# A two-layer encoder trunk on eight cores: the last pick of layer 0 added by VectorE, x added in PSUM, the first gather alone, the key product in halves

### What does this kernel compute?

```python
for l in range(2):
    x = x + mixer[l](rmsnorm(x, norm_mix[l]))
    h = rmsnorm(x, norm_ffn[l])
    q = (h @ w_q[l]).reshape(tokens, 8, 2, 128)
    s = einsum('phcd,hckd->phck', q, keys[l])            # 2 x 128 scores for a head
    sv, si = top_k(s, 16)
    cand = sv[:, :, 0, :, None] + sv[:, :, 1, None, :]   # 256 candidates
    top_s, pos = top_k(cand, 16)
    experts = take(si[:, :, 0, :, None] * 128 + si[:, :, 1, None, :], pos)
    act = gelu(einsum('phkd,pd->phk', u[l][experts], h))
    x = x + einsum('phk,phkd->pd', softmax(top_s) * act, v[l][experts])
return rmsnorm(x, norm_final)
```

### What does the change do?

Five things are changed. The last pick of layer 0 has no diagonal and no product: VectorE multiplies its v by the gate and adds PSUM, writing x. For that, x is added in PSUM by products with the identity in the middle of the picks, in both layers, and at the end of layer 1 ScalarE and VectorE read PSUM. The index of layer 0's first pick is written from the two lists' first entries, ahead of the other seven of its half, and gathered on its own. The key product's first four chunks wait for the first half of h alone. A root of one column takes two instructions a Newton step where it had three, with one more ahead. TensorE also makes 8 and 6 transposes with no use of their result ahead of the last pick of layers 0 and 1, and the late weight blocks wait for pick 125 to be used.

```diff
-def index_events(l, r):
-    return sum(ROUNDS[:l]) + l + r
+EARLY_EVENTS = [2, 1]
+def index_events(l):
+    return sum(ROUNDS[:l]) + sum(EARLY_EVENTS[:l])
+def used_events(i):
+    return i + 1 if i < PICKS[0] - 1 else i
+LAST_PICK = PICKS[0] - 1
+RESIDUAL_AT = [PICKS[0] // 2, PICKS[1] // 2]
+WARM = [8, 6]
...
 # SyncE: the rest of layer 1's weight blocks are loaded behind this wait
-            sp.wait_ge(pick_used, PICKS[0] - 3)
+            sp.wait_ge(pick_used, used_events(LAST_PICK - 2))
...
 # GpSimd, the gathers
-                    pool.wait_ge(idx_ready, index_events(l, r) + (1 if r == 0 else 2))
+                    pool.wait_ge(idx_ready, index_events(l) + (1 if r == 0 else EARLY_EVENTS[l] + r + 1))
+                        if r == l == 0 and k == 1:
+                            pool.wait_ge(idx_ready, index_events(l) + 2)
...
 # ScalarE, picks_gates
-                    link(act.activation(gates[:, k:k + 1], gates[:, k:k + 1], ACT.Copy, scale=weight[:, k:k + 1]))
+                    ins = act.activation(gates[:, k:k + 1], gates[:, k:k + 1], ACT.Copy, scale=weight[:, k:k + 1])
+                    if i == LAST_PICK:
+                        ins.then_inc(last_gate, 1)
+                        continue
+                    link(ins)
...
 # ScalarE, the end of layer 1
-            act.wait_ge(x_new, 3)
+            act.wait_ge(pick_used, used_events(sum(PICKS) - 1))
             act.wait_ge(sq_done, SQUARES[4])
-            act.activation(square[:, 0:PART], x_part, ACT.Square, accum_out=sums[:, 4, 0:1]).then_inc(sq_done, 1)
+            act.activation(square[:, 0:PART], ps_lg[:, 0, 0:PART], ACT.Square, accum_out=sums[:, 4, 0:1]).then_inc(sq_done, 1)
...
 # VectorE, inverse_root
+                half = ms[rows, 7:8]
+                if count == 1:
+                    mark(dve.tensor_scalar(half, squares, -0.5 / over, -0.5 * EPS, ALU.mult, ALU.add))
                 link(dve.tensor_scalar(m, squares, 1.0 / over, EPS, ALU.mult, ALU.add))
                 link(dve.tensor_scalar(r.bitcast(U32), m.bitcast(U32), -0.5, float(0x5F3759DF), ALU.mult, ALU.add))
                 for step in range(3):
-                    link(dve.tensor_tensor(t, r, r, ALU.mult))
-                    link(dve.scalar_tensor_tensor(out=t, in0=t, scalar=-0.5, in1=m, op0=ALU.mult, op1=ALU.mult))
+                    if count == 1:
+                        link(dve.scalar_tensor_tensor(out=t, in0=r, scalar=half, in1=r, op0=ALU.mult, op1=ALU.mult))
+                    else:
+                        (the two instructions of before)
...
 # VectorE, routed_half: the index of pick 0 of layer 0, ahead of the others
+                known = 0
+                if l == 0:
+                    known = 1
+                    dve.scalar_tensor_tensor(out=idx[:, 0:1], in0=si[:, 0, 0:1], scalar=float(KEYS), in1=si[:, 1, 0:1], op0=ALU.mult,
+                                             op1=ALU.add).then_inc(idx_ready, 1)
...
 # VectorE, the end of peer(l)
                 if l:
-                    dve.wait_ge(x_part_ready, COPIES)
-                    dve.wait_ge(pick_used, first_pick(l) + PICKS[l])
-                    dve.tensor_tensor(x_part, x_part, ps_lg[:, 0, 0:PART], ALU.add).then_inc(x_new, 1)
                     return
+                dve.wait_ge(last_gate, 1)
                 for half in range(2):
                     if half == 0:
-                        dve.wait_ge(sum_done, l + 1)
+                        dve.wait_ge(sum_done, 1)
                     else:
-                        dve.wait_ge(pick_used, first_pick(l) + PICKS[l])
-                    to = xo[:, half * COLS:(half + 1) * COLS]
-                    dve.tensor_tensor(to, to, ps_lg[:, half, :], ALU.add).then_inc(x_new, 1)
+                        dve.wait_ge(pick_used, used_events(LAST_PICK - 1))
+                    cols = slice(half * COLS, (half + 1) * COLS)
+                    dve.scalar_tensor_tensor(out=xo[:, cols], in0=slot(LAST_PICK)[1][:, cols], scalar=gates[:, LAST_PICK:LAST_PICK + 1],
+                                             in1=ps_lg[:, half, :], op0=ALU.mult, op1=ALU.add).then_inc(x_new, 1)
...
 # VectorE, the end of the kernel
-            dve.wait_ge(x_new, 3)
-            mark(dve.tensor_tensor(y_part, x_part, gain_part, ALU.mult))
+            dve.wait_ge(sq_done, SQUARES[4] + 1)
+            mark(dve.tensor_tensor(y_part, ps_lg[:, 0, 0:PART], gain_part, ALU.mult))
...
 # TensorE
+            def warm(count):
+                for _ in range(count):
+                    pe.transpose(ps_pv[:, 0:P], ident, ident)
+            def add_residual(l):
+                if l:
+                    pe.wait_ge(x_part_ready, COPIES)
+                    pe.matmul(ps_lg[:, 0, 0:PART], ident, x_part, start=False, stop=False, skip_group_check=True)
+                    return
+                for half in range(2):
+                    pe.matmul(ps_lg[:, half, :], ident, xo[:, half * COLS:(half + 1) * COLS], start=False, stop=False)
             def add_picks(l, part):
+                last = PICKS[l] - 1 if l else LAST_PICK - 1
                 for k in picks_in(l, part):
                     i = first_pick(l) + k
-                    pe.wait_ge(diag_ready, i + 1)
+                    if k == RESIDUAL_AT[l]:
+                        add_residual(l)
+                    if i == LAST_PICK:
+                        warm(WARM[0])
+                        continue
+                    if l and k == last:
+                        warm(WARM[1])
+                    pe.wait_ge(diag_ready, used_events(i))
...
-            pe.wait_ge(h_t_ready, TURN[2, 0, 1] + 1)
-            keys_or_values(0, bank_of("k"), range(C)).then_inc(mm_done, 1)
+            bank = bank_of("k")
+            pe.wait_ge(h_t_ready, TURN[2, 0, 0] + 1)
+            keys_or_values(0, bank, range(C // 2))
+            pe.wait_ge(h_t_ready, TURN[2, 0, 1] + 1)
+            keys_or_values(0, bank, range(C // 2, C)).then_inc(mm_done, 1)
```

More of the change, by code:

```diff
@@ L465, in trunk @@
         sum_done = sem("sum_done")
+        last_gate = sem("last_gate")
         x_new = sem("x_new")
@@ L593, in _ @@
                 for r in range(ROUNDS[l]):
-                    pool.wait_ge(idx_ready, index_events(l, r) + (1 if r == 0 else 2))
+                    pool.wait_ge(idx_ready, index_events(l) + (1 if r == 0 else EARLY_EVENTS[l] + r + 1))
                     for k in range(picks_of(l, r).start, picks_of(l, r).stop):
                         i = first_pick(l) + k
+                        if r == l == 0 and k == 1:
+                            pool.wait_ge(idx_ready, index_events(l) + 2)
                         if r == 0 and k == ROUND_PICKS[l][0] // 2:
-                            pool.wait_ge(idx_ready, index_events(l, r) + 2)
+                            pool.wait_ge(idx_ready, index_events(l) + EARLY_EVENTS[l] + 1)
                         if i >= SLOTS:
-                            pool.wait_ge(pick_used, i - SLOTS + 1)
+                            pool.wait_ge(pick_used, used_events(i - SLOTS))
                         elif i in LENT:
@@ L768, in picks_gates @@
                     link(act.activation(gates[:, k:k + 1], dots[:, k:k + 1], ACT.Gelu_apprx_tanh))
-                    link(act.activation(gates[:, k:k + 1], gates[:, k:k + 1], ACT.Copy, scale=weight[:, k:k + 1]))
+                    ins = act.activation(gates[:, k:k + 1], gates[:, k:k + 1], ACT.Copy, scale=weight[:, k:k + 1])
[3 more added lines that the diff above has]
+                    link(ins)
                     if i >= DIAGS:
-                        act.wait_ge(pick_used, i - DIAGS + 1)
+                        act.wait_ge(pick_used, used_events(i - DIAGS))
                     act.activation(diag[:, i % DIAGS, 0:width], spread, ACT.Copy, scale=gates[:, k:k + 1]).then_inc(diag_ready, 1)
@@ L890, in inverse_root @@
                 for step in range(3):
-                    link(dve.tensor_tensor(t, r, r, ALU.mult))
-                    link(dve.scalar_tensor_tensor(out=t, in0=t, scalar=-0.5, in1=m, op0=ALU.mult, op1=ALU.mult))
+                    if count == 1:
+                        link(dve.scalar_tensor_tensor(out=t, in0=r, scalar=half, in1=r, op0=ALU.mult, op1=ALU.mult))
+                    else:
+                        link(dve.tensor_tensor(t, r, r, ALU.mult))
+                        link(dve.scalar_tensor_tensor(out=t, in0=t, scalar=-0.5, in1=m, op0=ALU.mult, op1=ALU.mult))
                     ins = dve.scalar_tensor_tensor(out=r, in0=t, scalar=1.5, in1=r, op0=ALU.add, op1=ALU.mult)
@@ L1045, in routed_half @@
                 for rows, ks in shares(l, 0):
-                    ks = slice(ks.start, n, ks.step)
-                    ins = dve.scalar_tensor_tensor(out=idx[rows, 0:half], in0=place[rows, 0, ks], scalar=float(KEYS),
+                    ks = slice(ks.start + known * ks.step, n, ks.step)
+                    ins = dve.scalar_tensor_tensor(out=idx[rows, known:half], in0=place[rows, 0, ks], scalar=float(KEYS),
```

(6 more changed lines are left out.)

### What did one profiled run look like?

The page is one execution under the profiler, slowest core; times in us unless marked ns, Lnnn a source line. Parts: engine busy times, 40 slices in busy tenths (PEclk is TensorE's granted clock), DMA queues, the critical chain, the costliest instruction groups (busy, mean ns, idle before and its releaser), DMA issues.

```text
span 708.6 us, 6146 instructions; the slowest of 8 cores (696.2 to 708.6 us)
## 1 busy us (share of the span) xinstructions
PE 475.4 (67%) x1873; PEld 241.5 (34%) x1873; DVE 370.0 (52%) x959; ACT 250.4 (35%) x703; POOL 174.3 (25%) x171
## 2 busy tenths in 40 slices
PE   6997799989747657567487386396666886432332
PEld 5775565885212222122132131141222543200000
DVE  4674530773374474564653743834433428738443
ACT  4685341143242332342242243332232342524222
POOL 1000000303414324323233243152330003253430
PEclk9998999999989989979979979889999998555555
DMA  9997779798999999999999999999999996999993
GB/s 252 318 327 213 200 248 301 255 322 265 321 338 330 339 332 327 338 336 334 331 328 334 325 324 333 338 333 331 345 331 339 335 320 219 303 340 339 341 338 141
DMA packets 29216, 218.97 MB, mean 309 GB/s; under 512 B 3328, under 2 KB 3840, under 8 KB 6016
## 3 DMA queue, kind: packets, MB, share of 16 engines
q0 software_dynamic: 23040, 167.78, 70.6%
q1 hardware_dynamic: 6048, 50.74, 22.6%
q10 hardware_dynamic: 96, 0.07, 0.0%
HBM read 218.44 MB, written 0.13 MB: 308 GB/s over the span
## 4 chain that ended last, share of the span: by engine, by line
DMA 41%; PE 29%; DVE 13%; issue 8%; ACT 7%; POOL 1%; another core or an unknown queue 0%; SPq 0%; POOLq 0%; ACTq 0%; DVEq 0%
DMA slots<-uv,route 38%; PE ps_lg L1514 10%; PE ps_mm L1456 4%; DMA ring<-w 3%; PE ps_mm L1344 2%; ACT L768 1%; PE ps_mm L1286 1%; PE ps_mm L1280 1%; PE ps_mm L1283 1%; PE ps_lg L1509 1%; DVE product L1119 1%; ACT diag L772 1%; ACT w_hi L638 1%; PE ps_mm L1467 1%; POOL slots L604 1%
## 5 line engine op out<-in xcount | busy, mean ns | idle before, releaser
L1514 PE MATMUL ps_lg<-slots,diag 128*128 128x512 f32 x512 | 257.1, 644 | 134.4 <-ACT diag L772 131.2
L1119 DVE SCALAR_TENSOR_TENSOR product<-slots,h_rows 128x1024 bf16<-128x1024 f32 x160 | 194.2, 1225 | 234.9 <-DMA slots<-uv,route 234.8
L604 POOL DMA_INDIRECT slots<-uv,route x160 | 169.9, 1062 | 456.2 <-PE ps_lg L1514 257.8
L1514 PEld LDWEIGHTS ps_lg<-slots,diag 128*128 128x128 f32 x512 | 96.9, 202 | 292.5 <-ACT diag L772 198.8
L768 ACT ACTIVATE gates<-dots 128x1 f32<-128x1 f32 x160 | 32.0, 200 | 254.6 <-DVE product L1119 254.5
L1509 PE MATMUL ps_lg<-slots,diag 128*32 128x256 f32 x256 | 32.5, 617 | 63.6 <-ACT diag L772 59.7
L772 ACT ACTIVATE diag<-cf,gates 128x128 f32<-128x128 f32 (+1 forms) x160 | 61.7, 385 | 5.2
L769 ACT ACTIVATE gates<-gates,route 128x1 f32<-128x1 f32 x160 | 47.1, 294 | 5.2
L1509 PEld LDWEIGHTS ps_lg<-slots,diag 128*32 128x32 f32 x256 | 6.9, 140 | 89.6 <-ACT diag L772 84.3
L931 DVE TENSOR_TENSOR w_lo<-ring,w_hi 128x1024 fp32r<-128x1024 f32 x24 | 29.0, 1224 | 16.2 <-ACT w_hi L638 15.9
L638 ACT ACTIVATE w_hi<-ring 128x1024 fp32r<-128x1024 f32 x24 | 24.9, 1054 | 3.9 <-DMA ring<-w 3.9
(11 more groups left out here) (215 smaller groups left out, 504.4 us busy)
## 6 DMA issues: line engine op xcount, KB each, us to landing
ring<-w SPq DMA_DIRECT2D x13, 2048.0 KB, 12.4
ring_behind<-w SPq DMA_DIRECT2D x5, 2048.0 KB, 19.9
ring<-w SPq DMA_DIRECT2D x8, 512.0 KB, 14.0
slots<-uv,route POOLq DMA_INDIRECT x160
keys<-keys_t SPq DMA_DIRECT2D x2, 1024.0 KB, 15.8
slots<-w SPq DMA_DIRECT2D x1, 2048.0 KB, 13.7
h_t<-x_t SPq DMA_DIRECT2D x2, 512.0 KB, 7.8
gain<-gains SPq DMA_DIRECT2D x2, 512.0 KB, 11.6
```

The source lines that it names most:

```text
L604: pool.indirect_dma_start(out=slots[:, s * 2 * D:(s + 1) * 2 * D], out_offset=None, in_=uv[l], in_offset=bass.IndirectOffsetOnAxis(ap=idx[ ...
L1119: dve.scalar_tensor_tensor(out=product[:, k % 2, :], in0=slot(i)[0], scalar=1.0, in1=h_rows[:], op0=ALU.mult, op1=ALU.mult, accum_out=dots ...
L1514: ins = pe.matmul(ps_lg[:, half, :], diag[:, i % DIAGS, :], slot(i)[1][:, half * COLS:(half + 1) * COLS], start=(k == 0), stop=(k == PICKS ...
```

### What were the times without the change?

| | |
|---|---|
| time, median of 3 runs | 711.41 us (710.41 to 730.34) |
| profiled execution, its own time | 710.57 us |
| its span, slowest core | 708.6 us (all cores: 696.2 to 708.6) |
| PE, DVE, ACT, POOL busy | 67%, 52%, 35%, 25% |
| moved by DMA | 218.97 MB, mean 309 GB/s |
| chain that ended last | DMA 41%, PE 29%, DVE 13%, issue 8%, ACT 7% |

### What was predicted before the run?

The core was taken to wait mostly for gathered rows, with one dependent chain alone between the layers and at the end. Terms 3.5 + 0.5 + 0.9 - 0.5 + 0.3 = 4.7 us, some lost, gave 707.0 us, range 703.0 to 710.0.

### What happened to the run time?

The edit saved 0.87% of the run time.

The changed kernel took 705.24 us (median of 5 runs), the kernel before 710.66 us: a ratio of 0.9913, with a 95% interval of 0.9886 to 0.994, so between 4.3 and 8.1 us less. In some executions of any kernel here the cores of a die run some per cent longer at a lower clock; ratios, intervals, mean times and mean spans leave these out, and medians are of all executions, so a ratio is not quite that of the two medians.

What follows compares the result with a forecast made beforehand.

Steps and rivals of the forecast that it cites:

- The chain between the layers: From layer 0's last gate to the end of the keys: 9.9 us shortened by 3.5, or about 2.5 without TensorE's idling.
- Asking for the weights one pick later: Late weight blocks of layer 1: leaves layer 0's last gathers more bandwidth, perhaps 0.5 us, and no product misses its weights.
- The end: After layer 1's last gate: the addition to x goes and the root has fewer instructions, about 0.9 us gained.
- The six transposes: Ahead of layer 1's last pick: the extra transposes may push that pick back by some 0.5 us.
- The first gather: Start of layer 0: issued some 1.8 us earlier, but the eighth waits for a slot, so 0.3 us is counted.
- The rival: Between the layers: TensorE at low clock, late weights hold up queries and first routing, about 713 us; no separate chance given.

### Why was the prediction right, and where its terms missed?

The time before was 710.66 us, and the changed kernel took 705.24 us (ratio 0.9913, 0.9886 to 0.994); 707.0 us had been predicted, with 703.0 to 710.0 as the range. The forecast held. **The main cause of the gain is the shorter chain between the layers: from the last gate of layer 0 to the end of the key product it took 9.41 us before and 6.06 us after, as the mean of the eight cores.** With that part alone in the kernel, and the late weights, the first gather and the end as before, the ratio to the kernel before was 0.9949 (0.9918 to 0.998), 3.6 us less, while the end alone gave 0.9983 (0.9952 to 1.0014). What follows in layer 1 kept the gain: from the end of the keys to the first gather it took 33.43 us before and 33.49 after.

Some luck is in the total. The sum left out a loss of 2 us in layer 1, put down the bandwidth and the first gather for 0.8 us that the times do not show, and rested on the chip: where the kernel before took 705.26 us, the changed kernel with one line put back, or without its transposes, took 699.8 and 699.3 us, below the whole range.

- **The chain between the layers: the mechanism right, the size near.** The step was that the diagonal and the last pick's product leave the chain, that two VectorE additions of 0.69 us take their place (the two took 1.41 us), and that the keys overlap the second half's turn. For core 1, on which TensorE's clock was low before, 3.5 us had been predicted and 3.88 measured (9.94 to 6.06); for a core without that, 2.5 and 2.39 (8.45 on three cores to 6.06). The mean of 3.35 us is no test of the 3.5, since it depends on how many cores had the low clock. One detail was off: both additions had been put ahead of the first half's turn, but that turn starts once the first addition is done, and the keys began 2.33 us after the gate and not 2.8.
- **What the 3.35 us are made of.** Beginning the keys by halves is worth 0.65 us: without it the stretch was 6.71 us on every core. At full clock 2.39 us went in all, which leaves 1.74 us for the last pick's diagonal and product. The rest, 0.96 us on average, is clock: five cores before ran the stretch at a mean granted clock of 0.72 to 0.83 and took 9.67 to 10.71 us, and after the change all eight had 1.00. Part of that belongs to the later request of the weights, and not to the shorter chain: with the request one pick earlier the mean was 6.50 us in one kernel and 6.63 in another, so 0.4 to 0.6 us of it.
- **Asking for the weights one pick later: the step "leaves the last gathers more bandwidth, perhaps 0.5 us, and no product to miss its weights" failed in its second half, and its gain did not show in the time.** The last gathers did come closer (2.45 us apart on the profiled core, for 4.22 before). But DMA stood partly idle around the request, once the gathers asked for had landed, with a share of 0.81 in the last 8 us ahead of the gate where it had been 1.03 (mean of the cores). The blocks then reached into layer 1: all eight cores had a query product wait for a block, for up to 4.16 us, where none had before, and layer 1's gathers took 107.83 us for 105.85, with 34.5 to 35.5 MB moved in them for 33.6. With the request one pick earlier and all else as changed, those gathers took 104.4 us and no product waited, while the kernel with the later request and no transposes had 106.6 us on the same chip; but four cores lost the clock between the layers (7.10 to 7.27 us for 6.06). The two kernels' times were 699.84 and 699.33 us beside 705.26 for the kernel before: the request moves time from one stretch to another and is worth nothing that could be measured.
- **The end: 0.9 us less 0.5 us predicted, 0.93 us measured.** The addition and the shorter root gave 0.93 us (8.42 to 7.49 us from the last gate). The six transposes, put down for a loss of 0.5 us, held the last product up by about 0.05 us; without them the stretch was 7.46 to 7.53 us.
- **The first gather: 0.3 us counted.** It was issued alone 1.79 us ahead of the second, but on average only 0.93 us earlier than before, where 1.8 had been expected, and the stretch from first to eighth grew from 23.14 to 24.07 us, since the eighth waits for a slot that TensorE frees. The eighth stood at 155.03 us in both kernels. Its worth in the time was not settled.
- **The rival, that TensorE would enter the turns and keys at the low clock, did not come about, and not because of the transposes that were put in against it.** Without any of the transposes all eight cores still took 6.05 or 6.06 us. With the transposes but the weights asked for early, four of eight cores ran part of the stretch at 0.50. The transposes follow the product of the last pick but one at once and are over early; the cores differ in how long TensorE idled after that, 0.91 us on a core that kept its clock and 3.34 us on one that lost it. The Trainium skill, in "TensorE: Matmul & The Clock Gate" under "What's actually happening", says that the throttled state is the default and that activity releases it. The trace agrees: on the core that had idled 3.34 us the clock was 0.50 in the turns, which began at 543.78 us, and in the first keys, and 1.00 again in the window from 546.9 us, with the keys still running.

The gathers and the weight blocks share one bandwidth, which is why the later request gave back what it took. The Trainium skill, in "DMA: Bandwidth & Descriptors" under "Queues, rings and completion order", says that each DMA engine takes turns between the queues that have work for it. The trace agrees: with the blocks queued the last gather came 5.84 us after the one before it on one core, and 2.45 us after it where they were not yet asked for; as the mean of the cores 4.6 and 2.6 us in two kernels on the same chip.

### What carries over to other kernels?

In a kernel that is bound by gathers, look at the places where the gathers have run out and one chain of small steps is alone: there a step taken out shortens the chain by what it took, as the last pick's diagonal and product did, and halves of a product that start on halves of its input count too. A bulk load asked for behind a counter is a trade: early, it spreads the last gathers and may cost TensorE its clock; late, it leaves DMA idle and lands on the next stage's first use; look at the DMA share on both sides of it before moving it. Filler work that is meant to keep TensorE's clock should be tested without it, since here, with the weights asked for late, it did nothing.

### What did the runs show of the hardware that was not expected?

- The granted clock between the layers went with how long TensorE had idled just before, and with that, with what else was in the DMA queues. In the kernel before, idle times of 1.50 and 1.59 us ahead of the last pick's product were followed by 1.00, and those of 2.24, 2.56, 2.80, 3.02 and 3.55 us by 0.50; one core with 2.48 us kept 1.00, and with the end alone changed two cores lost it after 2.07 and 2.15 us, so the idle time just before does not decide alone. With the weights asked for early in the changed kernel, 1.33 to 1.74 us ahead of the turns went with 1.00 (four cores) and 2.37 to 3.34 us with 0.50 (four cores).
- The same stretch, with no DMA on its path, was reproduced to 0.01 us on all eight cores once the clock was 1.00 (6.05 and 6.06 us, and 6.71 and 6.72 us with the keys whole), while the first gathers of the changed kernel differed by more than 4 us from core to core (129.10 to 133.38 us). Comparing a stretch core by core resolved what the time of the slowest core could not.
- The kernel before took 705.26 us on one chip and 709.68 to 710.66 us in the other sets of runs, a difference as large as the gain, so only kernels timed side by side can be compared.
